# The block norms of a projection stage summed over four tokens a partition, with their roots on GpSimd and the rows spread by transfers

**Trace summary.** How to read it: one execution, slowest core, us unless ns; L and a number is a source line. 1 busy time by engine, 2 the same in 40 slices (tenths; PEclk the granted TensorE clock), 3 DMA queues, 4 the chain that set the end, 5 groups by cost and what they waited for, 6 DMA issues and landing times.

```text
span 2406.0 us, 52171 instructions; the slowest of 8 cores (2396.0 to 2406.0 us)
## 1 busy us (share of the span) xinstructions
PE 1950.2 (81%) x16917; PEld 1085.9 (45%) x16917; DVE 1694.1 (70%) x3338; ACT 1826.9 (76%) x2197; POOL 557.8 (23%) x530
## 2 busy tenths in 40 slices
PE   3667766752698888989899888898887699999997
PEld 1222222311355555555555555565443245555554
DVE  2797888887776766757575868611456499889986
ACT  3698889996699889999999999998456464444440
POOL 3444544443222211212121222200101010001100
PEclk9888888865699999999999999999999899999999
DMA  7445555626032322223233222160103043324406
GB/s 154 88 127 117 138 127 120 141 98 147 15 91 53 79 82 56 68 53 89 68 82 73 53 51 65 42 135 1 57 1 36 1 48 42 44 27 49 49 1 140
DMA packets 158468, 174.99 MB, mean 73 GB/s; under 512 B 64960, under 2 KB 131008, under 8 KB 156672
## 3 DMA queue, kind: packets, MB, share of 16 engines
q1 hardware_dynamic: 75152, 124.98, 18.5%
q0 software_dynamic: 83056, 46.67, 15.4%
HBM read 163.69 MB, written 54.61 MB: 91 GB/s over the span
## 4 chain that ended last, share of the span: by engine, by line
PE 34%; ACT 32%; DVE 15%; issue 12%; DMA 4%; POOL 2%; ACTq 1%; DVEq 1%; SPq 0%; POOLq 0%
ACT arena L1634 23%; PE psum L1444 9%; PE psum L1458 6%; PE psum L1223 4%; PE psum L1073 3%; DMA arena<-w_in 2%; DMA arena<-xt 2%; PE psum L1236 2%; DVE arena L2330 2%; ACT arena L1503 1%; DVE arena L1852 1%; PE psum L1395 1%; PE psum L1115 1%; PE psum L1375 1%; ACT arena L1535 1%
## 5 line engine op out<-in xcount | busy, mean ns | idle before, releaser
L1634 ACT ACTIVATE arena<-psum 128x1024 bf16<-128x1024 f32 x1024 | 988.4, 1023 | 52.7 <-PE psum L1223 47.6
L1223 PE MATMUL psum<-arena 96*128 96x512 bf16 x2048 | 615.3, 381 | 83.4 <-ACT arena L1634 57.1
L1236 PEld LDWEIGHTS psum<-arena 128*128 128x128 bf16 x8192 | 386.6, 98 | 251.8 <-issue 18.7
L1236 PE MATMUL psum<-arena 128*128 128x65 bf16 x8192 | 416.3, 193 | 4.3 <-DVE arena L2136 2.9
L1444 PE MATMUL psum<-arena 128*128 128x412 bf16 (+1 forms) x1760 | 323.9, 337 | 5.4 <-DVE arena L2330 2.4
L1742 ACT ACTIVATE arena<-psum,arena 128x410 f32<-128x410 f32 (+1 forms) x220 | 150.3, 692 | 230.8 <-PE psum L1444 197.4
L2330 DVE SCALAR_TENSOR_TENSOR arena<-psum,arena 128x410 f32<-128x410 f32 (+1 forms) x440 | 273.6, 642 | 27.3 <-ACT arena L1742 4.4
L879 POOL TENSOR_TENSOR arena<-arena 128x4 f32<-128x4 f32 x128 | 156.5, 1223 | 569.2 <-DVE arena L2090 569.2
L1073 PE MATMUL psum<-arena 128*128 128x512 bf16 (+1 forms) x1008 | 248.5, 406 | 30.7 <-DVE arena L1823 25.8
L1444 PEld LDWEIGHTS psum<-arena 128*128 128x128 bf16 x1760 | 169.3, 97 | 146.4 <-issue 14.0
L1223 PEld LDWEIGHTS psum<-arena 96*128 96x128 bf16 x2048 | 137.5, 97 | 166.9 <-issue 143.9
(11 more groups left out here) (252 smaller groups left out, 2740.3 us busy)
## 6 DMA issues: line engine op xcount, KB each, us to landing
ab<-arena SPq DMA_DIRECT2D x24, 1024.0 KB, 5.7
arena<-ab SPq DMA_DIRECT2D x48, 512.0 KB, 6.6
arena<-xt POOLq DMA_DIRECT2D x20, 1024.0 KB, 12.8
ab<-arena SPq DMA_DIRECT2D x16, 820.0 KB, 5.2
arena<-ab SPq DMA_DIRECT2D x32, 410.0 KB, 5.7
arena<-w_up POOLq DMA_DIRECT2D x44, 256.0 KB, 5.4
arena<-roots SPq DMA_DIRECT2D x35, 205.0 KB, 4.8
arena<-xt SPq DMA_DIRECT2D x4, 1640.0 KB, 9.8
```

Of the source, the lines that this page charges most:

```text
L1223: ins = pe.matmul(ps[2 * (i % 2) + half], lhsT=kt[0:96, t * 128:(t + 1) * 128], rhs=qt[0:96, q0 + 512 * half:q0 + 512 * (half + 1)], start ...
L1236: ins = pe.matmul(acc3(j // 4)[:, j % 4, 0:65], lhsT=PT[i % 4][:, 128 * j:128 * j + 128], rhs=vv3[:, t, 0:65], start=(t == 0 and j % 4 == ...
L1634: act.activation(out=PT[i % 4], in_=psum[:, b:b + 1024], func=AF.Exp).then_inc(ex.s, ex.tick(i))
```

**Old kernel.**

| what | value |
|---|---|
| time, median of 3 | 2427.26 us |
| the profiled execution | 2407.69 us, span 2406.0 us, slowest of 8 cores (2396.0 to 2406.0) |
| span busy | PE 81%, DVE 70%, ACT 76%, POOL 23% |
| 78 to 450 us (372 us, within stage A) | PE 264.0, DVE 312.3, ACT 335.4, POOL 166.1 us busy; granted clock 0.83; DMA share 0.54 |
| 440 to 480 us (40 us, y-branch blocks) | PE 30.0, DVE 34.3, ACT 39.1, POOL 20.0 us busy |
| chain of waits | squares of x (L1503) of blocks four apart begin at 279.92 and at 382.81 us |
| tap (L1852, DVE, 128x512) | mean 739 ns |
| evacuation of a projected 512 tokens (L1823, DVE) | 690 ns |
| cast of a convolved channel group (L1024, POOL) | mean 1049 ns |
| projection (L1073), 16 matmuls = two column groups | 3.49 us in the chain of waits |

**Reference program.**

```python
def rms_norm(x, g):
    return x * lax.rsqrt(jnp.mean(x * x, axis=-1, keepdims=True) + EPS) * g

h = rms_norm(x, attn_norm)                 # mean over 1024
proj = h @ w_in                            # [xr 512 | yg 512 | q latent 256 | kv latent 128 | rope key 32]
xf = depthwise_conv(xr, lru_conv_w[0], lru_conv_b[0], 3, 0)
r = sigmoid(block_diag(xf, w_a) + b_a); i = sigmoid(block_diag(xf, w_i) + b_i)
a = exp(-8 * r * softplus(-lam)); b = sqrt(1 - a * a) * (i * xf)     # then scans of (a, b)
c_q = rms_norm(proj[q latent], q_a_norm)   # mean over 256
c_kv = rms_norm(proj[kv latent], kv_a_norm)  # mean over 128
...                                        # attention, output projection, memory attention, ConvFFN
```

**Patch.** For iterations from 0 on, the norms of blocks below the halo (`by_rows`) change form: the squares become the stationary operand, taken at every fourth token, and a column of 1/D is the moving one, so that bank columns 0 to 7 hold the sums of four tokens a partition. VectorE adds EPS out of PSUM at `ct == 2` of its loop, GpSimd raises to -0.5 ahead of its casts, SyncE stores the rows to DRAM and loads them broadcast to all partitions. Ln and Exp on ScalarE stay for the other norms. On TensorE these sums stand between column groups 3 and 4 of the projection instead of behind group 5; on ScalarE the squares of x stand behind the tanhs instead of behind the square root.

```diff
@@ -136,6 +136,7 @@
     w_dn = din("w_down", [DFF, D])
     roots_d = nc.dram_tensor("roots", [40, 512], F32, kind="Internal").ap()
     ab_d = nc.dram_tensor("ab", [3 * NB + 2 * (-(-(CH + 1) // 512)), 2, 128, 4, 512], F32, kind="Internal").ap()
+    rows_d = nc.dram_tensor("rows", [5 * NB, 2, 512], F32, kind="Internal").ap()
     hf_d = nc.dram_tensor("hf", [4, 128, CH + 1], F32, kind="Internal").ap()
     out_d = nc.dram_tensor("out", [D, CH], F32, kind="ExternalOutput").ap()
@@ -193,6 +194,8 @@
         ONESB = bf(128)
         ONESF = f32(128)
         LP = f32(192)
+        NRT = [LP[:, 104 + 8 * i:112 + 8 * i] for i in range(2)]
+        SHARE = LP[:, 120:122].bitcast(BF16)
         lam_o, flg_o, ba_o, bi_o = (PPL[n][0] for n in ("lam", "flg", "ba", "bi"))
         fwo, fbo = PPL["fw"][0], PPL["fb"][0]
         CAR = f32(64)
@@ -390,6 +393,7 @@
         kv_mm, kv_w, k_sum, rk, kn, kt_mm, bq_mm, bq_w, bq_ss, bq_rb = (
             sig(n) for n in ("kv_mm", "kv_w", "k_sum", "rk", "kn", "kt_mm", "bq_mm", "bq_w", "bq_ss", "bq_rb"))
         id_w, q_root, q_in, o_nrm, tr_mm = (sig(n) for n in ("id_w", "q_root", "q_in", "o_nrm", "tr_mm"))
+        row_e, row_r, row_st, row_in = bq_w, q_root, q_in, wy_in
         wkt_in, ident, h_mm, hs_ex, hd_w = (sig(n) for n in ("wkt_in", "ident", "h_mm", "hs_ex", "hd_w"))
         on_sq, on_ss, on_ln, on_rb, on_done = (sig(n) for n in ("on_sq", "on_ss", "on_ln", "on_rb", "on_done"))
         wol_in, wom_in, wmq_in, wmo_in, c_mm, c_add = (sig(n) for n in ("wol_in", "wom_in", "wmq_in", "wmo_in", "c_mm", "c_add"))
@@ -469,12 +473,41 @@
             if 0 <= i + 3 < K1 or i + 3 == KB - 1:
                 yield "ss", i + 3
+        def by_rows(i):
+
+            return [u for u in norms(i) if i >= 0 and u[1] < KB - 1]
+
+        def by_act(i):
+            return [u for u in norms(i) if u not in by_rows(i)]
+
         A_ITERS = range(-5, NL + 1)
-        nrm_no = {}
+        nrm_key = []
         for i in A_ITERS:
-            for u in norms(i):
-                nrm_no[u] = len(nrm_no)
-        nrm_key = {v: k for k, v in nrm_no.items()}
+            if by_rows(i):
+                nrm_key.append(("rows", i))
+            nrm_key += by_act(i)
+        nrm_no = {u: b for b, u in enumerate(nrm_key)}
+        by_row_of = {u: i for i in A_ITERS for u in by_rows(i)}
+
+        def row_cols(i):
+            whats = [u[0] for u in by_rows(i)]
+            return slice(0 if "ss" in whats else 4, 4 if whats == ["ss"] else 8)
+
+        def norm_in(e, *u):
+            if u in by_row_of:
+                i = by_row_of[u]
+                e.wait_ge(row_in.s, row_in.at(i, by_rows(i)[0][0]))
+            else:
+                e.wait_ge(nrm_rb.s, nrm_rb.at(*u))
+
+        def norm_bank_free(e, u):
+            b = nrm_no[u] - 2
+            if b >= 0:
+                last = nrm_key[b]
+                if last[0] == "rows":
+                    e.wait_ge(row_e.s, row_e.at(last[1]))
+                else:
+                    e.wait_ge(nrm_ln.s, nrm_ln.at(*last))
         a_tiles = []
@@ -757,10 +790,26 @@
                     sp.dma_start(out=STGY3, in_=w_in[:, 512:1280].rearrange("(k p) c -> p k c", p=128)).then_inc(wy_in.s, wy_in.tick16("w"))
             for w in range(NL):
                 n = wins[w][3]
+                if by_rows(w):
+                    c = row_cols(w)
+                    sp.wait_ge(row_r.s, row_r.at(w))
+                    sp.dma_start(out=rows_d[w, c.start // 4:c.stop // 4, :].rearrange("g (p j) -> p g j", p=128),
+                                 in_=NRT[w % 2][:, c].rearrange("p (g j) -> p g j", j=4)).then_inc(row_st.s, row_st.tick16(w))
                 sp.wait_ge(g_s.s, g_s.at(w, "sq"))
                 if w:
                     sp.wait_ge(a_st.s, a_st.at(w - 1))
                 sp.dma_start(out=ab_d[w, 0, :, :, 0:n], in_=ta(w)[:, :, 0:n]).then_inc(a_st.s, a_st.tick16(w))
+                for what, k in by_rows(w)[::-1]:
+                    _, s, t0, n_ = blk(k)
+                    sp.wait_ge(row_st.s, row_st.at(w))
+                    if what == "ss":
+                        sp.wait_ge(pj_out.s, pj_out.at(k - 2, 5))
+                        out = rstd_of(k)
+                    else:
+                        sp.wait_ge(*((ckvn.s, ckvn.at(k - 1)) if k <= K1 else (cqn.s, cqn.at(k - 1, 1))))
+                        out = KRB
+                    sp.dma_start(out=out, in_=rows_d[w, 0 if what == "ss" else 1, :].partition_broadcast(128)).then_inc(
+                        row_in.s, row_in.tick16(w, what))
                 sp.wait_ge(g_b.s, g_b.at(w))
                 if w:
                     sp.wait_ge(b_st.s, b_st.at(w - 1))
@@ -863,6 +912,8 @@
             pool.memset(NEGH, -0.5)
             pool.memset(POSH, 0.5)
             pool.memset(ONESB, 1.0)
+            for c, d in enumerate((D, 128, 256)):
+                pool.memset(SHARE[:, c:c + 1], 1.0 / d)
             pool.memset(ONESF, 1.0).then_inc(consts.s, consts.tick("all"))
             pool.iota(IDF, [[1, 128]], base=0, channel_multiplier=-1, allow_small_or_imprecise_dtypes=True).then_inc(ident.s, ident.tick("f"))
             pool_stage_a(pool)
@@ -1017,6 +1068,11 @@
                             pool.wait_ge(g_i.s, g_i.at(i, ct))
                         pool.tensor_scalar(out=XC3[:, ct, 0:n], in0=tap_src(w, ct, 3), scalar1=PP[:, cwo + ct * 4 + 3:cwo + ct * 4 + 4],
                                            scalar2=ppc("cb", 4 * kw + ct), op0=ALU.mult, op1=ALU.add).then_inc(tap0.s, tap0.tick(w, ct))
+                    if by_rows(i):
+                        c = row_cols(i)
+                        pool.wait_ge(row_e.s, row_e.at(i))
+                        pool.tensor_tensor(out=NRT[i % 2][:, c], in0=NRT[i % 2][:, c], in1=NEGH[:, 0:1].to_broadcast([128, c.stop - c.start]),
+                                           op=ALU.pow).then_inc(row_r.s, row_r.tick(i))
                     for ct in range(4):
                         if w >= 1:
                             pool.wait_ge(g_mm.s, g_mm.at(w - 1, ct, 1))
@@ -1092,13 +1148,29 @@
                 if 0 <= i < NL:
                     gates(i, (2, 3))
                 if 0 <= i + 2 < KB:
-                    proj(i + 2, range(2, 6))
-                for u in norms(i):
-                    what, k = u
-                    b = nrm_no[u]
-                    if b >= 2:
-                        pe.wait_ge(nrm_ln.s, nrm_ln.at(*nrm_key[b - 2]))
-                    bank = ps[2 + b % 2]
+                    proj(i + 2, range(2, 4))
+                if by_rows(i):
+                    norm_bank_free(pe, ("rows", i))
+                    bank = ps[2 + nrm_no["rows", i] % 2]
+                    for what, k in by_rows(i):
+                        if what == "ss":
+                            pe.wait_ge(xsq.s, xsq.at(k))
+                            parts, c = [XSQ3[:, kc, :] for kc in range(8)], 0
+                        elif what == "kv":
+                            pe.wait_ge(kvsq.s, kvsq.at(k))
+                            parts, c = [CKSQ[:, 0:512]], 1
+                        else:
+                            pe.wait_ge(kvsq.s, kvsq.at(k, 1))
+                            parts, c = [CKSQ[:, 0:512], CKSQ[:, 512:1024]], 2
+                        for j in range(4):
+                            o = j + (0 if what == "ss" else 4)
+                            for q, part in enumerate(parts):
+                                ins = pe.matmul(bank[:, o:o + 1], lhsT=part.rearrange("p (t j) -> p j t", j=4)[:, j, :], rhs=SHARE[:, c:c + 1],
+                                                start=(q == 0), stop=(q == len(parts) - 1))
+                        ins.then_inc(nrm_mm.s, nrm_mm.tick(what, k))
+                for what, k in by_act(i):
+                    norm_bank_free(pe, (what, k))
+                    bank = ps[2 + nrm_no[what, k] % 2]
                     if what == "kv":
                         pe.wait_ge(kvsq.s, kvsq.at(k))
                         ins = pe.matmul(bank, lhsT=ONESB[:, 0:128], rhs=CKSQ[:, 0:512], start=True, stop=True)
@@ -1113,7 +1185,9 @@
                         sq = XHSQ3 if k == KB - 1 else XSQ3
                         for kc in range(8):
                             ins = pe.matmul(bank[:, 0:n], lhsT=ONESB[:, 0:128], rhs=sq[:, kc, :], start=(kc == 0), stop=(kc == 7))
-                    ins.then_inc(nrm_mm.s, nrm_mm.tick(*u))
+                    ins.then_inc(nrm_mm.s, nrm_mm.tick(what, k))
+                if 0 <= i + 2 < KB:
+                    proj(i + 2, range(4, 6))
                 if 0 <= i + 3 < KB:
                     if i + 3 == 0:
                         pe.wait_ge(wx.s, wx.at("all"))
@@ -1529,6 +1603,8 @@
                             g_t.s, g_t.tick(i, ct, 1))
                 gate_branch(i + 2, (0, 1))
+                if i > -3:
+                    squares(i + 3)
                 if 0 <= i < NL:
                     for ct in range(4):
                         act.wait_ge(g_t.s, g_t.at(i, ct, 0))
```

(22 more changed lines are left out.)

**Estimate beforehand.** Stage A was taken as bound by ScalarE, busy 335 of 372 us; with the change a loop through x's load costs +58 us, iterations without squares return 15: +43 us, so 2470 us, range 2425 to 2505.

**Effect.** Slower: a run takes 2.9% more time than it did.

The kernel with the change takes 2489.47 us (median) against 2428.28 us before: ratio 1.0288, 95% interval 1.0256 to 1.0321, so it is slower, by 61 us between the two medians. The ratio of these medians is 1.0252, a little under the interval of the measured ratio, which by itself makes 62 to 78 us; why the two differ is not shown. In the traces the difference is 80.9 us (spans 2486.9 and 2406.0), because the execution profiled before, 2407.69 us, lies 20 us under that kernel's timed runs. The traces show where the time is, the timed runs how much it is.

The account below looks back on a forecast made before the run.

Parts of the forecast that it names:

- The main cause: Stage A: x's load, squares, sums, VectorE's add, taps and third cast close a loop within one iteration, 30.5 us.
- What was too wide: Stage A: the loop holds for about 12 iterations, ScalarE reaching the squares some 9 us early and waiting.
- The length of the ring: Stage A loop: load 12.8, squares 3.6, sums 3.6, then projection, evacuations, taps and cast: 30.5 us.
- The norm sums: Loop term on TensorE: sums of the squares of x, 3.6 us at the old matmuls' length, as a bound.
- The way from the sums to the next issue: Loop terms: column group 4 1.8, evacuation and taps 2.8, rope key evacuation and taps 3.5, two taps 1.4, cast 1.0 us.
- projection group 4: Loop term on TensorE: column group 4 of the projection, after the sums, takes 1.8 us.
- The count of iterations: Stage A: the loop holds for about 12 iterations at 4.8 us each, +58 us.
- the gain: Six iterations with cq or the last kv alone: load and one function pair saved, 2.6 us each, -15 us.
- The slack of the rows: Rows' store and loads, behind a 1 MB store, should land before VectorE ends its iteration, some 12 us after the add.
- The way to the other side: Stage A: x lands in 8.9 us, taps run ahead, 13 iterations give back 3 us each: 2373 us; faster 0.16.
- The squares' move: ScalarE, stage A: squares of x for block i+3 move from behind the square root to behind the tanhs, 331.33 to 323.03.

**Why the prediction was right, and where it was not.**

The kernel was forecast at 2470 us, range 2425 to 2505, slower with 0.80; it took 2489, slower by 61 us where 43 were forecast.

**The main cause is as forecast: the load of x closes a ring, a chain of waits that comes back to the load one iteration later.** The first stage goes through the tokens in blocks, one an iteration. The load for the next block is issued behind GpSimd's third cast; that cast needs VectorE's taps, these now stand behind VectorE's add of the norm sums and behind projection groups 4 and 5, which TensorE now does after the sums; the sums need the squares of x, and these need the load issued one iteration before. Before the change the same cast needed no squares of its own iteration, and ScalarE came to them last. Of the thirteen iterations between the issue of block 3's load and that of block 16's, ten grew from 23.5 to 30.4 us from one issue to the next. The number that shows the cause: with half of x loaded the load is 5.3 us shorter in these ten, and they fall back to 23.8 us, where the kernel before gains nothing from the same cut (ratio 1.0014). With x issued one cast later, 2.1 us further behind the add, the thirteen go from 30.7 to 33.2 us in the mean.

**What was too wide in it** is that every iteration was taken to be such a ring, with ScalarE some 9 us early. ScalarE waits for x in ten of the thirteen, 6.8 to 9.4 us each. In the other three, which also make the rope keys' angles, x lies ready for 2.1 to 2.4 us before ScalarE comes; they took 30.2 to 32.0 us before, 31.5 to 32.2 after, and 31.3 to 31.6 with half of x.

**The length of the ring** was forecast at 30.5 us, and the distance of the squares is 30.9 in the mean; one iteration read leg by leg takes 31.5. Its sum is right, but its terms missed and partly cancelled, which is luck. The load was put at 12.8 us and takes 12.7 in the ten iterations. The norm sums were put in at 3.6 us, the length of the eight wide matmuls, as a bound; the 32 matmuls of one column take 1.2 us. The way from the sums to the next issue was put at 10.5 us and takes 12.8 in that iteration: projection group 4 was put at 1.8 us, but TensorE has been idle for 6.47 us, waiting for the squares before it, and VectorE gets the group 3.5 us after the sums' end, eight matmuls at 0.43 us each, the 1.2 GHz level, where the forecast went by 16 matmuls in 3.49 us, 0.22 each, the 2.4 GHz level. In the stage the granted clock fell from 0.83 to 0.72. With half of x loaded TensorE is idle for 0.26 us there in the iteration read, the matmuls take 0.22 us each, and the way from the add to the issue is 10.5 us in the mean of the ten, against 12.4. So the slower matmuls follow from the wait in the ring and add about 2 us to it; the clock was not changed by itself.

**The count of iterations and the gain** were both mis-sized. The ring was counted 12 times at 4.8 us, +58 us. In the trace, from the issue of block 3's load to that of block 16's, thirteen iterations take 399.6 us instead of 328.0: +71.6 us. In the last iterations of the stage, which make no squares of x, 15 us were to come back. From the issue of block 16's load to the matmuls that sum the rope keys' squares it is 150.5 us, and was 150.2, so nothing came back. ScalarE saves its table load and functions there, but VectorE waits for rows, 19.8 us in six waits: three of the 4 KB stores of the rows take 4.2 to 6.8 us there, each followed by a large store on the same queue, and the row's load goes out only behind the row's store. Whether these waits are what ate the gain is not shown: with the q latent's norms put back on ScalarE the kernel took 2494.33 us in the one time that can be compared, no sign of a gain.

**The step that was left out** is the start: the norm of the first block's kv latent is applied at 95.3 us instead of 83.8, and the load for block 3 goes out at 95.8 instead of 84.3. In the iteration before, TensorE's sums wait for x of block 2, and projection groups 4 and 5 of block 1, which used to run first, wait behind them. That is 11.5 us in the trace and stood in no term. These three add up to the 83.4 us by which the stage ends later: 11.5 + 71.6 + 0.3, where 0 + 58 - 15 = 43 was forecast. That the timed runs are only 61 us apart brings the measured time nearer to the forecast than its steps were. With half of x the same three are 12.3, 4.3 and 6.3 us: what is left of the slowdown then, ratio 1.0106, is mostly the start and the end, and no longer the ring.

**The slack of the rows** was judged rightly for the iterations with squares of x: the row transfers were to land before VectorE ends its own work. VectorE's six waits for rows all end at 520.3 us or later, behind the last squares of x at 478.7. This holds only with x issued late: with the load of x issued ahead of the casts the rows landed in 12.1 us instead of 5.5, VectorE waited 90.0 us for them, and the kernel took 2505 to 2507 us. There the ring closes by another way: the load waits for projection groups 4 and 5 to free its buffer, and these stand behind the sums. The way from VectorE's add to the issue is 7.9 us shorter and the load 7.1 us longer (18.9 against 11.8 in the mean), so the iteration is 29.9 us instead of 30.7.

**The way to the other side**, 2373 us if x were no limit, asked for a shorter load. With half of x loaded the load lands in 7.9 us, and the kernel still takes 2434 to 2451 us, with 25.8 us from squares to squares, no less than the 25.5 before the change, and ScalarE still waits for x in ten of the thirteen iterations, 28 us in all. So even a load shorter than the shortest assumed there, 8.9 us, leaves a wait for x in the iteration, and the 3 us an iteration that ScalarE was to give back never appear.

**The squares' move** does not make the ring. Alone on the kernel before it costs 0.37%; put back behind the square root in the kernel with the change it leaves 2516 us, as then the square root ends when x lands, and the three iterations with the angles grow to 38.3 to 38.8 us. By the dependencies, what makes the ring is the place of the sums and of VectorE's add ahead of groups 4 and 5 and of most taps. That place was not changed by itself, since the rows would then leave later and be waited for; that the load's length and its place of issue set the iteration is shown by the runs, that the new place of the sums is what closed the ring is read from the program's order and the traces.

The Trainium skill, page "ScalarE: Activation LUTs", section "What ACT_TABLE_LOAD costs", gives about 1283 ns for a table load; the trace agrees with 1.28 us. That is part of the work saved here, and in the ten iterations of the ring ScalarE's work was not what bound them.

**What to carry to other kernels.**

Before an operation is moved up in one engine's program, follow what its result releases in the others, down to the issue of the next load: if the ring comes back to the operation within one iteration, the load's whole time to landing stands in the iteration, as it did here in ten of thirteen, however idle the engines are. Look at each iteration by itself, too: a mean over unlike ones hides which of them the ring holds. Busy time taken off the busiest engine is worth nothing once such a ring is longer than that engine's work. A load issued earlier is not for that reason there earlier: look at which large transfers it then meets.

**What the runs showed of the hardware.**

- Of the 1 MB loads of blocks 4 to 15 in the kernel after, the three that meet no 1 MB store land in 8.7 to 9.0 us, and the nine behind which such a store goes out 2.3 us later land in 11.4 to 14.1 us. Over the kernel such a load lands in 13.1 us in the median when it goes out behind the third cast, and in 19.4 us when it goes out 0.6 us behind a 1 MB store and just ahead of the rows' two 256 KB loads, with another 1 MB store before it lands; the rows' loads go from 5.5 to 12.1 us. The Trainium skill, page "DMA: Bandwidth & Descriptors", section "Queues, rings and completion order", says that each DMA engine takes turns between the queues that it has work for, a packet at a time. The trace agrees in that both transfers are slowed at once, on two queues. The same page's fit in "Anatomy of one DMA — SWDGE (gpsimd) path", 2.0 us plus bytes over 436 GB/s, would make this load an estimated 4.4 us; the shortest in any run here of the whole load is 8.5 us, and the measurement decides.
- The 32 matmuls with one moving column and squares at every fourth token as the stationary operand take 1.21 us, 38 ns each, against 3.57 us for the eight matmuls of 512 columns that they replace.
- With x issued behind the fourth cast, the last two casts of an iteration on GpSimd take 3.62 us while VectorE multiplies two 128x2048 f32 tiles for 2.69 us, where the casts ahead of them take 0.61 and 1.00 us. The Trainium skill, page "GPSIMD Engine Reference", section "Specifications", says that GpSimd shares its SBUF interfaces with VectorE and is held up by instructions of VectorE with two SBUF inputs; the trace agrees, the multiply has two.
